# A transformer kernel on one Trainium2 core: queries and keys turned in pairs of heads, zero products in the attention's first rounds, and a raw place of its own for the last step of the input projection

## Chip, cores and metric

The kernel runs on one NeuronCore of one Trainium2 (trn2) chip. The metric is the device time of one execution in microseconds (us), lower is better.

## The reference, cut to what matters

Two stacked blocks over 256 tokens of width 1024, each with two layers. Only the first block's mixer is touched by the change; the rest runs after it and beside nothing of it.

```python
def first_block(...):
    h = layer_norm(x, emb_ln_g, emb_ln_b)
    for l in range(DEPTH):                                  # DEPTH = 2
        mix = hybrid_mixer(h, w_in[l], ...)
        h = layer_norm(ALPHA * h + mix, ...)
        xa = memory_cross_attention(h, mem, ...)
        h = layer_norm(ALPHA * h + xa, ...)
        f = swiglu(h, ...) if l % 2 == 0 else moe_swiglu(h, ...)
        h = layer_norm(ALPHA * h + f, ...)
    return h

def hybrid_mixer(h, w_in, ...):
    z = h @ w_in                     # 1024 x (1952 projected columns + 3072 gate columns)
    ya = neighborhood_attention(...) # 4 heads of 64, with a bias
    yb = blocked_attention(...)      # 8 query heads of 64 over 2 key heads
    yc = blocked_attention(...)      # 4 heads of 96 (64 + 32 with rotary angles)
    merged = gates[0] * (ya @ w_proj_a) + gates[1] * (yb @ w_proj_b) + gates[2] * (yc @ w_proj_c)
    return merged @ w_out
```

After the first block a second block of two layers follows, each with two feed-forward halves and an attention mixer. Everything is float32.

## The kernel before, in words

The program is written out engine by engine; the engines meet at semaphores, and each engine keeps its written order. SP issues nearly all weight loads, POOL the small ones (gains, biases, constants), ScalarE and VectorE split weights and activations, TensorE multiplies.

**Products.** A float32 product is made of three products of rounded parts: high by high, high by low, low by high (`three`, lines 618 to 620). A weight tile therefore passes through four stations. SP loads it raw. ScalarE makes the high part (`hi_cut`, line 2177), VectorE subtracts it from the raw tile for the low part (`lo_cut`, line 1300), and TensorE multiplies. All products run in *steps*: a step is 512 columns (or fewer) of a weight matrix with 1024 rows, for two tiles of 128 tokens. One step is 2 x 8 x 3 matmuls. The names of the phases and their numbers of steps stand in `PHASES`; the mixer of a layer has `in` (4 steps, the last only 416 columns wide), `gate` (6), `merge` (2) and `out` (2).

**Places.** High and low parts have two places each, by the step's parity, so a high cut of step s waits until TensorE has ended step s - 2. Raw tiles have one main place (`raw_gu`, two halves of 1 MB); the first step of some phases lies aside, in `projected` (`ASIDE`). `LAY_BEFORE[s]` is the step that had the same raw place before step s, and SP issues a half of step s only when VectorE has cut that half of `LAY_BEFORE[s]` low (`load_step`). So in one place load, high cut, low cut and the next load follow each other.

**Order on VectorE.** `vector_linear` cuts both low halves of step s + 1 first and then copies the two finished product tiles of step s out of their banks (line 1991, in the phase `in`). TensorE may begin a product tile only when the bank that it takes, that of two tiles before, has been read.

**Gates and preparation.** While TensorE multiplies the gate columns, VectorE and POOL prepare heads beside it: norms, rotary angles, the neighbourhood bias, the 96-wide heads. When all is ready, TensorE turns the first two heads' queries and keys halfway through the last gate step (`turn_first`).

**Attention.** `turn_heads` (TensorE), `vector_heads` and `scalar_heads` go through 21 rounds for 16 heads. In round i TensorE turns queries and keys of head i (L713; four turnings of 128 tokens by 64 or 96 columns: two for queries, two for keys), turns the softmax weights of head i - 4 (L744), multiplies queries by keys for head i - 2 (L618 to L620 with `down_hi`, `down_lo`) and weights by values for head i - 5 (L764). ScalarE copies turned queries and keys to `down_hi` and VectorE their rest to `down_lo`; these lie where the feed-forward keeps its down weights. VectorE takes the maximum, ScalarE the exponentials. In rounds 6 and 10 VectorE also cuts a half of a merge step (L1300). The first four heads carry a bias, which costs VectorE two more operations each. Turning means a matmul with the identity; the result lands in PSUM, banks 6 and 7 for queries and keys.

Of the kernel before, what the change touches and what calls it, by code (L numbers as in the profile page):

```python
# [9 lines left out]
P = 128  # L10
# [3 lines left out]
CH = 512  # L14
# [89 lines left out]
LOADED, LAY_BEFORE, _last = [0] * STEPS, [None] * STEPS, {True: None, False: None}  # L104
for _s in range(STEPS):
    LAY_BEFORE[_s] = _last[_s in ASIDE]
    LOADED[_s] = 1 + (0 if LAY_BEFORE[_s] is None else LOADED[LAY_BEFORE[_s]])
    _last[_s in ASIDE] = _s
# [26 lines left out]

_qk = []
for _name, _c in _heads:
    _qk.append((_name, {"memory": 2 * _c, "mix2": _c // 2}.get(_name[0], _c)))
# [39 lines left out]
def program(nc, A, C, out):  # L178
    ctx = ExitStack()
    with ctx:  # L180
# [10 lines left out]
        wl = sb("w_lo", [P, 2, KT, CH], F32R)  # L191
        dh = sb("down_hi", [P, 2, D], F32R)
        dl = sb("down_lo", [P, 2, D], F32R)
# [42 lines left out]

        SM = S[:, 2048:3072].rearrange("p (b t n) -> p b t n", b=2, t=2)
# [22 lines left out]
        def over(name, shape, offset, dt=F32R):  # L260
            return nc.alloc_sbuf_tensor_at(name, shape, dt, offset=offset)
        SEL_R = over("gather", [P, 2, NT, P], at_z + 8 * NT * D, F32)
# [29 lines left out]
        s_lda = [sem("raw_aside_first_half_loaded"), sem("raw_aside_second_half_loaded")]  # L292
        s_ldd = sem("raw_down_loaded")
# [91 lines left out]
        def lag_of(heads):  # L385
            return 1 if heads[0]["nk"] == 2 else 2

        def qk_at(heads, h, k):

            dk = slice(0, heads[h]["dk"])  # L390
            return (dk, h % 2, k) if lag_of(heads) == 1 else (dk, h % 3 // 2, h % 3 % 2)

        def rounds(heads):

            n, lag = len(heads), lag_of(heads)
            for i in range(n + lag + 3):
                yield i, [x if 0 <= x < n else None for x in (i, i - lag, i - lag - 2, i - lag - 3)]

        def raw_half(s, u):

            if s in ASIDE:
                return Z[:, u, 0:4 * CH].rearrange("p (k n) -> p k n", n=CH)
            return rawg[:, 4 * u:4 * u + 4, :]

        def loaded(s, u):

            return (s_lda if s in ASIDE else s_ld)[u], 32 * LOADED[s]
# [14 lines left out]
        def load_step(s, srcs):  # L422
            if s in LAST_SUMS:
                Y.wait_ge(s_av, LAST_SUMS[s])
            if s == STEP["in2", 0]:

                Y.wait_ge(passes[0]["sc"], 2 * EXPERTS)
            for u in range(2):
# [280 lines left out]
        def turn_head(a):  # L709
            d, b = mixer_heads[a], 6 + a % 2  # L710
            for j in range(2):
                for t in range(NT):
                    ins = T.transpose(bank[b][0:d["dk"], (2 * j + t) * P:(2 * j + t + 1) * P], (d["q"], d["k"])[j](t), ident[:, :])  # L713
            ins.then_inc(s_qkt, 1)

        def turn_first(l):

            T.wait_ge(s_ready, l + 1)
            turn_head(0)
            turn_head(1)  # L720
# [8 lines left out]
        def turn_heads(name, beside=()):  # L729
            heads, h0, n0 = HEADS[name[0]], HEAD[name], 16 * name[1]  # L730
            lag = lag_of(heads)
            pieces = iter(beside)
            for i, (a, b_, c_, d_) in rounds(heads):
                if a is not None and a >= 2:

                    T.wait_ge(s_qkl, n0 + a - 1)
                    turn_head(a)
# [8 lines left out]
                if b_ is not None:  # L746
                    d, b = heads[b_], b_ % 2
                    T.wait_ge(s_qkl, n0 + (b_ + 1) * d["nk"])
                    if b_ >= 2:
                        T.wait_ge(s_ex, h0 + b_ - 1)  # L750
                        T.wait_ge(s_max, h0 + b_ - 1)
                    for t in range(NT):
                        for k in range(d["nk"]):
                            x = qk_at(heads, b_, k)
                            q, kk = ([m[x][:, c0:c0 + SEQ] for m in (QKH, QKL)] for c0 in (0, SEQ))
                            ins = three(halves(b)[:, t, :], q, kk, t, k == 0, k == d["nk"] - 1)
# [485 lines left out]
        def tensor_engine():  # L1242
            T.wait_ge(s_ident, 16)
            turn_residual("emb", 0)
# [1446 lines left out]
```

## Time and profile before

| | us |
|---|---|
| three timed runs | 3026.62, 3001.99, 3026.67 (median 3026.62) |
| the profiled execution, its own time | 2995.43 |
| its span, first to last instruction | 2994.1 |
| TensorE busy in the span | 2878.2 (96%) |
| VectorE busy | 2055.2 (69%) |
| ScalarE busy | 1549.6 (52%) |
| mean granted TensorE clock | 0.991 of full speed |

Times in the rows below are microseconds from the span's start. PE is TensorE, PEld its weight load, DVE VectorE, ACT ScalarE, POOL GpSimd. A matmul's duration includes its pipeline, so the distance between two starts, not the duration, tells what one costs in a row of many. L numbers are lines of the kernel before.

### The profile page before, as it was taken

What the parts mean: (1) busy time and instruction counts of PE and PEld (TensorE: products, weight loads), DVE (VectorE), ACT (ScalarE), POOL (GpSimd) and SP (SyncE); (2) the same over time, 40 slices, a digit from 0 to 9 for tenths busy, and PEclk for the clock granted to TensorE, in tenths of its full rate; (3) what the DMA queues carried; (4) which work ended last, traced back from release to release, by engine and by line L of the source; (5) the groups of instructions that cost most, each with busy time, mean ns of one, the idle gap of its engine ahead of it and who ended that gap; (6) DMA issues with size and microseconds to landing.
All of it is one profiled execution on the core that took longest, in us unless ns stands there. A gap on an engine that the chain in (4) does not pass through costs nothing.

```text
span 2994.1 us, 36156 instructions
## 1 busy us (share of the span) xinstructions
PE 2878.2 (96%) x13789; PEld 2372.5 (79%) x13789; DVE 2055.2 (69%) x2735; ACT 1549.6 (52%) x1921; POOL 128.9 (4%) x137
## 2 busy tenths in 40 slices
PE   7999999899999999999999989999999999999999
PEld 5788788678777888888888868877778788777787
DVE  5687544567847888988898865577655545777644
ACT  3463344236335777777777643445454444355443
POOL 2100000110000000000000000010000000100000
PEclk9999999999999999999999999999999999999999
DMA  7435366362546999999999855443455556443553
GB/s 225 141 119 178 117 215 203 101 191 93 188 157 252 360 331 350 368 353 332 344 374 354 286 163 197 155 163 126 155 170 194 184 172 208 128 154 128 168 184 127
DMA packets 302403, 629.46 MB, mean 210 GB/s; under 512 B 19768, under 2 KB 136560, under 8 KB 302224
## 3 DMA queue, kind: packets, MB, share of 16 engines
q1 hardware_dynamic: 282384, 555.09, 53.1%
q10 hardware_dynamic: 15104, 58.20, 5.6%
q0 software_dynamic: 4736, 13.77, 2.1%
q8 instruction: 113, 1.85, 0.3%
q14 instruction: 66, 0.54, 0.1%
HBM read 625.94 MB, written 1.05 MB: 209 GB/s over the span
## 4 chain that ended last, share of the span: by engine, by line
PE 83%; DVE 9%; ACT 4%; DMA 2%; issue 1%; POOL 0%; SPq 0%; ACTq 0%; DVEq 0%
PE bank L618 22%; PE bank L620 21%; PE bank L619 21%; PE bank L806 9%; DVE w_lo L1300 4%; ACT w_hi L2177 2%; DMA raw_gu<-in_w_in 2%; PE bank L1051 1%; PE bank L764 1%; PE bank L959 1%; PE bank L968 1%; PE bank L817 1%; PE bank L1071 1%; ACT xT_hi L2206 1%; PE bank L683 0%
## 5 line engine op out<-in xcount | busy, mean ns | idle before, releaser
L618 PE MATMUL bank<-w_hi,xT_hi 128*128 128x512 f32 (+2 forms) x2544 | 1004.3, 395 | 55.4 <-DVE w_lo L1300 17.1
L620 PE MATMUL bank<-w_hi,xT_lo 128*128 128x512 f32 (+2 forms) x2544 | 982.1, 386 | 0.0
L619 PE MATMUL bank<-w_lo,xT_hi 128*128 128x512 f32 (+2 forms) x2544 | 980.9, 386 | 0.0
L1300 DVE TENSOR_TENSOR w_lo<-raw_gu,w_hi 128x2048 fp32r<-128x2048 f32 (+2 forms) x238 | 532.2, 2261 | 193.3 <-ACT w_hi L2177 192.0
L2177 ACT CAST w_hi<-raw_gu 128x2048 fp32r<-128x2048 f32 (+2 forms) x238 | 442.3, 1887 | 337.6 <-DMA raw_gu<-in_w_in 124.3
L618 PEld LDWEIGHTS bank<-w_hi,xT_hi 128*128 128x128 f32 x2544 | 481.4, 189 | 166.2 <-issue 33.8
L620 PEld LDWEIGHTS bank<-w_hi,xT_lo 128*128 128x128 f32 x2544 | 480.8, 189 | 97.5
L619 PEld LDWEIGHTS bank<-w_lo,xT_hi 128*128 128x128 f32 x2544 | 482.0, 189 | 89.6 <-issue 1.0
L1794 DVE TENSOR_TENSOR down_lo<-raw_down,down_hi 128x2048 fp32r<-128x2048 f32 x55 | 126.1, 2293 | 312.4 <-ACT down_hi L2382 312.4
L2382 ACT CAST down_hi<-raw_down 128x2048 fp32r<-128x2048 f32 x55 | 104.9, 1907 | 244.2 <-PE bank L806 242.0
L1850 DVE TENSOR_TENSOR w_lo<-gates,w_hi 128x1024 fp32r<-128x1024 f32 (+1 forms) x150 | 168.6, 1168 | 0.9 <-DVE row_params L1899 0.6
L1850 DVE TENSOR_TENSOR w_lo<-raw_gu,w_hi 128x1024 fp32r<-128x1024 f32 (+1 forms) x146 | 161.7, 1152 | 0.2
L2422 ACT CAST w_hi<-gates 128x1024 fp32r<-128x1024 f32 (+1 forms) x150 | 146.4, 1012 | 13.5 <-PE bank L620 12.9
L2422 ACT CAST w_hi<-raw_gu 128x1024 fp32r<-128x1024 f32 (+1 forms) x146 | 140.1, 1001 | 13.0 <-PE bank L620 12.5
L806 PE MATMUL bank<-down_hi,hiddenT_hi 128*128 128x512 f32 x440 | 136.3, 391 | 4.9 <-DVE hiddenT_lo L1815 4.9
L524 POOL TENSOR_TENSOR rstd<-sums,minus_half 128x1 f32<-128x1 f32 (+5 forms) x32 | 61.2, 1912 | 1793.6 <-DVE sums L1424 1363.9
L806 PE MATMUL bank<-down_lo,hiddenT_hi 128*128 128x512 f32 x440 | 136.2, 391 | 0.0
L806 PE MATMUL bank<-down_hi,hiddenT_lo 128*128 128x512 f32 x440 | 136.2, 391 | 0.0
L618 PE MATMUL bank<-w_hi,stretchT_hi 128*128 128x512 f32 x288 | 113.0, 392 | 0.0
L619 PE MATMUL bank<-w_lo,stretchT_hi 128*128 128x512 f32 x288 | 112.8, 392 | 0.0
L620 PE MATMUL bank<-w_hi,stretchT_lo 128*128 128x512 f32 x288 | 112.6, 391 | 0.0
L2377 ACT ACTIVATE scratch<-bank,rstd 128x256 f32<-128x256 f32 x88 | 41.5, 471 | 114.1 <-PE bank L620 111.4
(349 smaller groups left out, 3946.6 us busy)
## 6 DMA issues: line engine op xcount, KB each, us to landing
raw_gu<-in_w_in SPq DMA_DIRECT2D x152, 512.0 KB, 4.6
raw_down<-in_ffn_w_down ACTq DMA_DIRECT2D x55, 1024.0 KB, 4.9
raw_gu<-in_moe_w_gu SPq DMA_DIRECT2D x90, 512.0 KB, 7.5
gates<-in_moe_w_gu SPq DMA_DIRECT2D x82, 512.0 KB, 7.1
raw_gu<-in_ffn_w_gate SPq DMA_DIRECT2D x82, 512.0 KB, 4.5
raw_gu<-in_ffn_w_up SPq DMA_DIRECT2D x82, 512.0 KB, 5.5
gates<-in_moe_w_down SPq DMA_DIRECT2D x66, 512.0 KB, 6.2
raw_gu<-in_moe_w_down SPq DMA_DIRECT2D x48, 512.0 KB, 6.1
```

The source lines that it names most:

```text
L524: Q.tensor_tensor(rs[:, c0:c0 + width], ss[:, c0:c0 + width], mhalf[:, 0:width], ALU.pow).then_inc(s_root, 1)
L618: T.matmul(acc, ah[:, tok], bh, start=start, stop=False)
L619: T.matmul(acc, ah[:, tok], bl, start=False, stop=False)
L620: return T.matmul(acc, al[:, tok], bh, start=False, stop=stop)
L806: mm = T.matmul(bank[2 * t + m][:, :], x[:, k, tok], w[:, k, m * CH:(m + 1) * CH], start=i == 0 and k == 0 and x is hh and w is dh, stop=i ...
L1300: V.tensor_tensor(wl[:, par, 4 * u:4 * u + 4, 0:width], raw_half(s, u)[:, :, 0:width], wh[:, par, 4 * u:4 * u + 4, 0:width].bitcast(F32), ...
L1794: V.tensor_tensor(dl[:, :, :], rawd[:, :, :], dh[:, :, :].bitcast(F32), ALU.subtract).then_inc(s_lod, 1)
L1850: V.tensor_tensor(CUT_LO[p % CUT_RING][:, cs], RAW[p % RAW_RING][:, cs], CUT_HI[p % CUT_RING][:, cs].bitcast(F32), ALU.subtract).then_inc( ...
L2177: K.copy(wh[:, par, 4 * u:4 * u + 4, 0:width], raw_half(s, u)[:, :, 0:width]).then_inc(s_hi, 1)
L2377: K.activation(SG[:, t, :], bank[4 + t][:, 0:HCH], ACT.Silu, scale=scale).then_inc(s_si, 1)
L2382: K.copy(dh[:, :, :], rawd[:, :, :]).then_inc(s_hid, 1)
L2422: K.copy(CUT_HI[p % CUT_RING][:, cs], RAW[p % RAW_RING][:, cs]).then_inc(q["hi"], 1)
```

## The change

It has three parts, all in the mixer of the first block, in both layers.

1. **Raw places for the last step of `in`.** `SPARE` holds that step (one per layer). Its raw halves lie over `down_hi` and `down_lo`, which are free then. SP loads it without waiting for step 2's low cut; in layer 1 it waits for the last down product of layer 0's feed-forward. The gate steps' chain of raw places goes past it.
2. **Queries and keys two heads at a time.** A *unit* is two heads of 64, side by side in 128 rows, or one head of 96. Six pairs and four single heads make ten units where there were sixteen heads. The eight query heads over two key heads share keys: two pairs of heads use one turned pair of keys, in which the same key head stands twice (`PAIR_KEYS`, two new VectorE copies a layer). The scores read rows 0 to 63 or 64 to 127 of a unit.
3. **Zeros.** In rounds 2, 3, 4 and 5 TensorE multiplies zeros, 3, 2, 7 and 4 times, 512 columns of bf16 each, into a bank that is written afterwards.

TensorE also waits at its start until the zeros are set.

```diff
+SPARE = {STEP["in", l] + dict(PHASES)["in", l] - 1 for l in range(DEPTH)}
...
-    LAY_BEFORE[_s] = _last[_s in ASIDE]
+    _place = "aside" if _s in ASIDE else "spare" if _s in SPARE else "main"
+    LAY_BEFORE[_s] = _last.get(_place)
...
+        PAIR_KEYS = U[:, :, 768:768 + GQA_KV * P]
...
+        RAW_SPARE = [over(f"raw_spare{u}", [P, 4, CH], (at_dh, at_dl)[u], F32) for u in range(2)]
...
+        def unit_of(h):
+            return h // 2 if h < 2 * PAIRS else h - PAIRS
+        def unit_begun(a):
+            return None if a is None or (a < 2 * PAIRS and a % 2) else unit_of(a)
+        def unit_columns(u):
+            if u < 2:
+                return zc(AQ + u * P, P), zc(AK + u * P, P)
+            if u < PAIRS:
+                v = u - 2
+                q = zc(BQ + v * P, P)
+                return (q,) if v % 2 else (q, lambda t: PAIR_KEYS[:, t, v // 2 * P:(v // 2 + 1) * P])
+            h = u - PAIRS
+            return zc(QC + h * 96, 96), zc(KF + h * 96, 96)
...
+            if s == STEP["in", 1] + dict(PHASES)["in", 1] - 1:
+                Y.wait_ge(s_dn, SLOT["ffn", 0] + NFF)
...
+        ZEROS = {2: (3, 3), 3: (3, 2), 4: (3, 7), 5: (5, 4)}
+        def run_zeros(b, n):
+            for _ in range(n):
+                T.matmul(bank[b][:, :], zb[:, 0:P], zb[:, :], start=True, stop=True)
...
             for i, (a, b_, c_, d_) in rounds(heads):
-                if a is not None and a >= 2:
-                    T.wait_ge(s_qkl, n0 + a - 1)
-                    turn_head(a)
+                if i in ZEROS:
+                    run_zeros(*ZEROS[i])
+                u = unit_begun(a)
+                if u is not None and u >= 2:
+                    T.wait_ge(s_qkl, n0 + u - 1)
+                    turn_unit(u)
...
+                pairs = PAIR_KEYS[:, t, :].rearrange("p (h a d) -> p h a d", a=2, d=HD)
+                i = V.tensor_copy(pairs, heads3(Z[:, t, :], BK, GQA_KV).unsqueeze(2).to_broadcast([P, GQA_KV, 2, HD]))
```

In what follows, waits stand in brackets by the semaphore's name. On SP, in layer 0, the loads of `in` steps 2 (its second half), 3 and gate step 0 stood so before:

```order
L435 DMA raw_gu<-in_w_in 128x2x512 [waits w_lo_cut]
L435 DMA raw_gu<-in_w_in 128x2x512
L435 DMA raw_gu<-in_w_in 128x2x416 [waits w_lo_cut]
L435 DMA raw_gu<-in_w_in 128x2x416
L435 DMA raw_gu<-in_w_in 128x2x416 [waits w_lo_cut]
L435 DMA raw_gu<-in_w_in 128x2x416
L435 DMA raw_gu<-in_w_in 128x2x512 [waits w_lo_cut]
L435 DMA raw_gu<-in_w_in 128x2x512
```

and now:

```order
L477 DMA raw_gu<-in_w_in 128x2x512 [waits w_lo_cut]
L477 DMA raw_gu<-in_w_in 128x2x512
L477 DMA raw_spare_49<-in_w_in 128x2x416 x2
L477 DMA raw_spare_50<-in_w_in 128x2x416 x2
L477 DMA raw_gu<-in_w_in 128x2x512 [waits w_lo_cut]
L477 DMA raw_gu<-in_w_in 128x2x512
```

The load of step 3 has lost its two waits and goes to places of its own; the first wait behind it is that of gate step 0, which now asks for step 2's low cut.

On TensorE, the attention's round 3 and the beginning of round 4 before (`projected` holds queries and keys, `scratch` the softmax weights, `down_hi` and `down_lo` the turned queries and keys):

```order
L713 MATMUL bank<-ident,projected 64x128 [waits qk_lo_cut]
L713 MATMUL bank<-ident,projected 64x128 x3
L618 MATMUL bank<-down_hi 128x256 [waits qk_lo_cut]
L619 MATMUL bank<-down_lo,down_hi 128x256
L620 MATMUL bank<-down_hi,down_lo 128x256
L618 MATMUL bank<-down_hi 128x256
L619 MATMUL bank<-down_lo,down_hi 128x256
L620 MATMUL bank<-down_hi,down_lo 128x256
L713 MATMUL bank<-ident,projected 64x128 [waits qk_lo_cut]
L713 MATMUL bank<-ident,projected 64x128 x3
L744 MATMUL bank<-ident,scratch 128x128 [waits exponentials]
L744 MATMUL bank<-ident,scratch 128x128 x3
```

and now:

```order
L776 MATMUL bank<-zeros 128x512 x2
L660 MATMUL bank<-down_hi 128x256 [waits qk_lo_cut]
L661 MATMUL bank<-down_lo,down_hi 128x256
L662 MATMUL bank<-down_hi,down_lo 128x256
L660 MATMUL bank<-down_hi 128x256
L661 MATMUL bank<-down_lo,down_hi 128x256
L662 MATMUL bank<-down_hi,down_lo 128x256
L776 MATMUL bank<-zeros 128x512 x7
L755 MATMUL bank<-ident,projected 128x128 [waits qk_lo_cut]
L755 MATMUL bank<-ident,projected 128x128
L755 MATMUL bank<-ident,token_scratch 128x128 x2
L794 MATMUL bank<-ident,scratch 128x128 [waits exponentials]
```

The turnings of heads 3 and 4 have gone, two and seven zero products stand there, and the four turnings of round 4 are now those of a pair (its keys come from `token_scratch`).

On TensorE, from the value products of round 6 into round 7, before:

```order
L764 MATMUL bank<-projected,scratch 128x64 [waits weights_kept]
L764 MATMUL bank<-projected,scratch 128x64 x3
L713 MATMUL bank<-ident,projected 64x128 [waits qk_lo_cut]
L713 MATMUL bank<-ident,projected 64x128 x3
L744 MATMUL bank<-ident,scratch 128x128 [waits weights_kept,exponentials]
L744 MATMUL bank<-ident,scratch 128x128 x3
```

and now:

```order
L812 MATMUL bank<-projected,scratch 128x64 [waits weights_kept]
L812 MATMUL bank<-projected,scratch 128x64 x3
L794 MATMUL bank<-ident,scratch 128x128 [waits weights_kept,exponentials]
L794 MATMUL bank<-ident,scratch 128x128 x3
L660 MATMUL bank<-down_hi 128x256 [waits max_ready,exponentials,qk_lo_cut]
```

Round 7 begins no unit, so its weights' turning follows the value products directly.

## Rows read from the trace of the kernel before

**Rows 1.** Page, part 4: the chain that ended last, by engine.

```profile
PE 83%; DVE 9%; ACT 4%; DMA 2%; issue 1%; POOL 0%; SPq 0%; ACTq 0%; DVEq 0%
```

**Rows 2.** Waits of TensorE, whole span: us in total, times, longest us.

```profile
PE bank L618 <- DVE projected L1991: 12.8, 4, 5.0
```

**Rows 3.** Timeline of PE, layer 0, `in`: start us, us, engine, line, operation.

```profile
55.84 0.39 PE L620 MATMUL bank<-w_hi,xT_lo 128*128 128x512 f32 x1
61.26 0.72 PE L618 MATMUL bank<-w_hi,xT_hi 128*128 128x416 f32 x1 [5.03 <-DVE projected L1991]
...
72.86 0.35 PE L620 MATMUL bank<-w_hi,xT_lo 128*128 128x416 f32 x1
73.05 0.39 PE L618 MATMUL bank<-w_hi,xT_hi 128*128 128x512 f32 x1
```

**Rows 4.** Timeline of ACT, layer 0: high cuts of step 3.

```profile
48.67 1.59 ACT L2177 CAST w_hi<-raw_gu 128x1664 fp32r<-128x1664 f32 x1 [4.94 <-DMA raw_gu<-in_w_in]
57.10 1.58 ACT L2177 CAST w_hi<-raw_gu 128x1664 fp32r<-128x1664 f32 x1 [6.85 <-DMA raw_gu<-in_w_in]
```

**Rows 5.** Timeline of DVE, layer 0: low cuts of steps 2 and 3, copies of step 2.

```profile
41.95 4.50 DVE L1300 TENSOR_TENSOR w_lo<-raw_gu,w_hi 128x2048 fp32r<-128x2048 f32 x2 [1.31 <-ACT w_hi L2177]
...
58.71 1.89 DVE L1300 TENSOR_TENSOR w_lo<-raw_gu,w_hi 128x1664 fp32r<-128x1664 f32 x1 [6.54 <-ACT w_hi L2177]
60.52 1.28 DVE L1991 COPY projected<-bank 128x512 f32<-128x512 f32 x2
```

**Rows 6.** Stretches: us, busy by engine, then PEclk, DMA share, GB/s.

```profile
64.00:66.00 2.00, 2.00 (x8) 1.91 (x7) 0.59 (x1) 0.25 (x1) 0.00 (x0) 0.50 0.79 230
608.00:612.00 4.00, 1.20 (x6) 0.82 (x5) 3.09 (x3) 1.25 (x2) 0.00 (x0) 1.00 0.68 217
```

**Rows 7.** Timelines of ACT and PE, layer 1, `in`, step 3.

```profile
607.01 1.59 ACT L2177 CAST w_hi<-raw_gu 128x1664 fp32r<-128x1664 f32 x1 [4.59 <-DMA raw_gu<-in_w_in]
...
611.17 0.46 PE L618 MATMUL bank<-w_hi,xT_hi 128*128 128x416 f32 x1 [2.81 <-DVE projected L1991]
```

**Rows 8.** Timeline of PE, layer 0: first turnings, then rounds 2 to 7.

```profile
146.68 1.04 PE L713 MATMUL bank<-ident,projected 128*64 128x128 f32 x8
...
150.30 0.60 PE L713 MATMUL bank<-ident,projected 128*64 128x128 f32 x4
...
151.73 0.63 PE L713 MATMUL bank<-ident,projected 128*64 128x128 f32 x4
...
154.16 0.63 PE L713 MATMUL bank<-ident,projected 128*64 128x128 f32 x4 [0.90 <-DVE down_lo L1623]
154.70 0.66 PE L744 MATMUL bank<-ident,scratch 128*128 128x128 f32 x4
...
156.33 0.63 PE L713 MATMUL bank<-ident,projected 128*64 128x128 f32 x4
...
159.31 0.60 PE L713 MATMUL bank<-ident,projected 128*64 128x128 f32 x4
159.75 0.60 PE L744 MATMUL bank<-ident,scratch 128*128 128x128 f32 x4
...
162.12 0.60 PE L713 MATMUL bank<-ident,projected 128*64 128x128 f32 x4
```

**Rows 9.** Timeline of ACT, layer 0: the end of head 0's exponentials.

```profile
154.46 0.19 ACT L2270 ACTIVATION_READ_ACCUMULATOR scratch<-scratch,rstd 128x1 f32 x1
```

**Rows 10.** Timeline of DVE, layer 0: last copy of the preparation, merge's cut in round 6.

```profile
144.69 0.22 DVE L1541 COPY projected<-projected 128x128 f32<-128x128 f32 x1
...
163.51 2.27 DVE L1300 TENSOR_TENSOR w_lo<-raw_gu,w_hi 128x2048 fp32r<-128x2048 f32 x1
```

**Rows 11.** Timeline of PE, layer 0: the small fp32 products of the 96-wide heads.

```profile
135.46 1.02 PE L790 MATMUL bank<-scratch 128*128 128x512 f32 x2
136.32 1.45 PE L789 MATMUL bank<-scratch 128*128 128x384 f32 x4
```

## Prediction before the run

> **What bounds the kernel now.** I read the chain of waits first: TensorE holds 83% of it [rows 1], so time is won only where TensorE stands still, runs at its lower clock, or does work that can go. Next the waits of TensorE over the whole span: 12.8 us in four waits put down to VectorE's L1991, the copy that empties a product bank in the `in` phase [rows 2]. The timeline shows the longest: after step 2 of `in` in layer 0 TensorE stops at 55.84 and begins step 3 at 61.26 [rows 3].
>
> The copy is only the last link. It runs at 60.52 on VectorE, behind a low cut of step 3 at 58.71 [rows 5], whose high cut began at 57.10, 6.85 us idle until a DMA landed [rows 4]. That DMA is the second half of step 3. It shares one raw place with step 2, so SP could not issue it before step 2's second low cut ended (41.95 + 4.50 = 46.45 [rows 5]); it then took 10.65 us. VectorE empties banks in program order, after the cuts of the next step, and so a late raw half held up copies that were ready. The stop also costs clock: at 64 to 66 us the granted clock is 0.50, the lower level of 1.2 GHz [rows 6]. Layer 1 has the same stop, 2.81 us, again behind a DMA-bound cut at 607.01 [rows 7]; there the clock stayed 1.00 [rows 6].
>
> In the attention TensorE is nearly full. I call a round Rn by the head whose queries and keys it could begin. From R6 on four turnings (L713) open each round, 2.81 us start to start (159.31 to 162.12 [rows 8]); only R4 shows a wait, 0.90.
>
> **The change part by part.** *Raw places of their own for step 3.* The load is issued right behind step 2's, which waits for the low cut of step 1. That cut is long past, since step 2 itself was already being cut at 41.95 [rows 5]. High cut and low cut of step 3 then wait for TensorE to end step 1 only, some 10 us before its end of step 2. Step 3 should start one matmul after 55.84, at 56.07. It has 48 matmuls of 416 columns, 0.19 us each at full clock (72.86 to 73.05 [rows 3]): 9.1 us, so gate step 0 starts at 65.2, not 73.05. That is **-7.9 us**: 5.2 of standing and 2.7 of low clock (11.79 between 61.26 and 73.05, less 9.1).
>
> What is late next? Gate step 0 takes over the main place, its second half issued at 46.45. Priced as the half that it replaces (10.65 us, by 1024 to 832 KB: 13.1) it lands at 59.6; a high cut of 1.90 and a low cut of about 2.3 end at 63.9, and TensorE wants it 12 matmuls of 0.227 into that step, at 67.9. Four microseconds of cover; if the landing slips past 63.6 it eats the gain. The rest of the gate phase hangs on TensorE's own steps, so the shift should last. In layer 1 the stop of 2.81 goes: **-2.8 us**. At worst, when the gate half is late in the same way, it gives nothing. SP's new wait there is for the feed-forward's last down product; behind it in the queue stands gate step 0, which itself waits for a low cut that comes later, so I price the wait at nothing.
>
> *Pairs.* Before, 14 rounds of each layer turn four tiles. After, the six rounds R6 to R11 turn 2, 0, 4, 0, 2 and 0. Four turnings take 0.44 (159.31 to 159.75 [rows 8]); the 128-row turning L744 shows the same busy time, so I take 0.11 a piece at any width. 24 pieces become 8: -1.76 us a layer. R12 to R15 keep their four. This counts fully if TensorE still sets the pace, and for nothing if VectorE does. VectorE drops every other low cut of queries and keys and has one bump of 2.27 at 163.51 [rows 10]. By the new round lengths (2.59, 2.37, 2.81) the exponentials behind that bump are due within 0.2 us of their use, against a stall of that size before. I take -1.7.
>
> *Zeros.* Sixteen matmuls of 512 columns a layer: 3, 2, 7 and 4 in R2 to R5. The trace of before has no such matmul in bf16. From below I take a turning, 0.11; from above a full fp32 one of 512 columns, 0.43 (135.46 to 136.32, two [rows 11]); nearest in length are the weight products, 0.227 start to start, which I use. R2 was 1.43 (150.30 to 151.73), of it 0.54 turnings: now 3 x 0.227 + 0.89 = 1.57. R3: 1.34. R4 then starts at 153.21; seven zeros and four turnings bring it to 155.34. Head 0's exponentials, done at 154.65 before [rows 9], come 0.14 later and no longer bind. The weights' turning L744 moves from 154.70 to 155.34, and R5 (2.98 less 0.54, plus 0.91) puts R6 at 160.3 instead of 159.31: +1.0 a layer. At 0.11 it is -0.4, at 0.43 it is +4.2. Pairs and zeros: **-0.7 a layer, -1.5 in all** (ends -4.5 and +8.4, the latter with the pairs worth nothing).
>
> For a bf16 matmul of 512 columns the Trainium skill (TensorE: Matmul & The Clock Gate, "Wait — 56ns, not 53.3ns?") gives 215.7 ns start to start. No run here shows it yet; by it the sixteen cost 0.2 us less a layer, and the total below would be 0.4 lower.
>
> Another rule speaks on the turnings. Before, they filled 64 columns of the array and the weights' turnings beside them 128. The Trainium skill (TensorEngine Tiling (Array Packing), Key Properties) says that a change of tiling mode drains the engine, which would make each removed group worth more than its own pieces. The row disagrees: L744 starts 0.44 behind four 64-column turnings at 159.31, which is 0.11 each with nothing between [rows 8]. I add nothing for it; 0.1 us at each of the twelve rounds concerned would be 1.2 a layer more.
>
> *Smaller edits.* Two copies of 128x256 a layer lengthen VectorE's preparation by about 0.3 each; it ended at 144.69 + 0.22 [rows 10] against its use at 146.68 [rows 8], so 1.8 us of cover hides 0.6. If that were gone it would cost 0.6. TensorE's wait for the cleared zeros at the start ends long before its first turning. Fewer casts on ScalarE are off the path.
>
> **Sum.** -7.9 - 2.8 - 1.5 = -12.2 us against the profiled execution's own 2995.43 (span 2994.1): 2983.2. The three timed runs have a median of 3026.62, with 3001.99 the lowest; the profiled one is 31 below the median. The edits sit in stretches that nothing there ties to that difference, so I subtract the same: **3014.4**, 0.4% less, inside the 1% that a measurement of this kernel can tell from no change.
>
> **The rivals.** *The spread of the runs.* Two timed runs lie at 3026.6, one 24.6 lower, twice my sum. If the median of the new runs falls beside the lowest, it reads 3001.99 - 12.2 = 2989.8, over 1% faster, with the same mechanism. For it: one run in three and the profiled one are low. Against: the median was high.
>
> *The gate half lands late.* Step 3 is early, but gate step 0 now meets the small bias loads that made step 3's half take 10.65 us. A landing at 67.5 would put 3.9 back in layer 0, and the same in layer 1 its 2.8: total -5.5, 3021.1. Against it stand four microseconds of cover.
>
> *Attention turns dearer.* VectorE sets the pace in R6 to R11, so the pairs give nothing, and the zeros cost what they take: +1.0 a layer, total -8.7, 3017.9; with zeros at 0.43, +8.4 - 10.7 = -2.3, 3024.3.
>
> *The clock falls in the attention.* With fewer turnings TensorE waits for softmax in the rounds without any, and the granted clock drops to 0.50 as it did behind the stop at 55.84 [rows 6]. R6 to the last value product is some 38 us; at half speed 15 us of it, over both layers, costs what the rest saves. Each layer wholly at the lower level adds about 32, and the two are alike: 3078, slower. Against: at 611.17 a stop of 2.81 left the clock alone [rows 6, 7], and my longest new wait is 0.2.
>
> **How the numbers follow.** Forecast 0.55; spread 0.15; late gate half 0.08; dearer attention 0.15; clock 0.05; rest 0.02. The likeliest gives 3014. The range runs from the lowest run with the larger gain (3001.99 - 15.2 = 2987, the profiled run lying lower still, so 2984) up to the unhelped median, 3028. Faster by over 1% needs 2996 or less: the spread, 0.15. Slower by over 1% is the clock rival and part of the rest, 0.05. Within 1%: 0.80.
>
> **What would show it.** Right: step 3 of `in` starts within 0.3 us of step 2's end in both layers, the clock is 1.00 from 56 on, gate step 0 starts near 65 in layer 0, the sixteen zeros take 3.4 to 3.7 us a layer, rounds R7, R9 and R11 take 2.4. Wrong: a wait on a raw half in gate step 0, idle time of a microsecond in R7 to R11, a granted clock under 1.00 between 150 and 200, or an attention over 1 us longer than before.

## Result and the profile after

| | before | changed |
|---|---|---|
| median, 12 executions each on one chip, us | 3001.52 | 2979.61 |
| lowest to highest | 2994.43 to 3026.67 | 2976.74 to 2985.76 |
| profiled execution, own time / span | 2995.43 / 2994.1 | 2979.41 / 2978.0 |
| TensorE busy, us | 2878.2 | 2874.3 |
| granted clock, mean | 0.991 | 0.992 |

The ratio is 0.9913, with a 95% interval of 0.9885 to 0.9942: 0.9% faster, where 0.4% was forecast, and the time lies under the range. The spans of the profiled executions differ by 16.1 us (forecast 12.2), the medians by 21.9. The other thing to see is the spread: five of the twelve executions before lie between 3010 and 3027, while all twelve after lie within 9 us. Most of this study is about those five.

The chain of the changed kernel (page, part 4), which answers to [rows 1]:

```profile
PE 85%; DVE 9%; ACT 3%; issue 1%; DMA 1%; POOL 0%; ACTq 0%; SPq 0%; DVEq 0%
```

Waits of TensorE behind the copy of a product bank, L2033 in the changed kernel, which answers to [rows 2]:

```profile
PE bank L660 <- DVE projected L2033: 4.9, 2, 2.8
```

Four waits have become two. The two left (2.79 at 33.57, 2.16 at 573.90) belong to an earlier step of `in` and stood there before. PE's timeline at the end of step 2, and from step 3 into gate step 0 in layer 0, against [rows 3]:

```profile
56.84 0.39 PE L662 MATMUL bank<-w_hi,xT_lo 128*128 128x512 f32 x1
57.07 0.35 PE L660 MATMUL bank<-w_hi,xT_hi 128*128 128x416 f32 x1
...
65.84 0.35 PE L662 MATMUL bank<-w_hi,xT_lo 128*128 128x416 f32 x1
66.03 0.39 PE L660 MATMUL bank<-w_hi,xT_hi 128*128 128x512 f32 x1
```

Step 3 follows step 2 after 0.23 us, without a wait, and lasts 8.96 us. Before, it was 17.2 us from the end of step 2 to gate step 0, now 9.2. ScalarE's high cuts, against [rows 4]:

```profile
46.44 3.08 ACT L2219 CAST w_hi<-raw_spare 128x1664 fp32r<-128x1664 f32 x2 [1.72 <-PE bank L662]
57.32 1.91 ACT L2219 CAST w_hi<-raw_gu 128x2048 fp32r<-128x2048 f32 x1 [7.80 <-PE bank L662]
59.69 1.92 ACT L2219 CAST w_hi<-raw_gu 128x2048 fp32r<-128x2048 f32 x1 [0.46 <-DMA raw_gu<-in_w_in]
```

Both halves of step 3 are cut one behind the other, and the idle time ahead of them now ends with TensorE, not with a DMA. The last row is the gate half that takes over the main place: its high cut waits 0.46 us for the landing, at 59.7. The same two windows of time as in [rows 6] (the second holds gate products now, not step 3), with the same columns (busy of PE, PEld, DVE, ACT, POOL, then PEclk, DMA share, GB/s):

```profile
64.00:66.00 2.00, 2.00 (x12) 2.00 (x11) 0.43 (x1) 0.00 (x0) 0.00 (x0) 1.00 1.05 397
608.00:612.00 4.00, 4.00 (x19) 3.32 (x18) 2.29 (x1) 2.00 (x2) 0.00 (x0) 1.00 0.28 105
```

In the attention of layer 0 the first turnings, some zeros, and the openings of rounds 4, 6, 7, 8, 9, 10, 11 and 12 on PE, against [rows 8]:

```profile
138.35 1.03 PE L755 MATMUL bank<-ident,projected 128*128 128x128 f32 x8
...
145.06 1.68 PE L776 MATMUL bank<-zeros 128*128 128x512 bf16 x7
146.59 0.38 PE L755 MATMUL bank<-ident,projected 128*128 128x128 f32 x2
...
151.71 0.39 PE L755 MATMUL bank<-ident,projected 128*128 128x128 f32 x2
...
154.31 0.61 PE L794 MATMUL bank<-ident,scratch 128*128 128x128 f32 x4
...
156.69 0.39 PE L755 MATMUL bank<-ident,projected 128*128 128x128 f32 x2
...
159.63 0.65 PE L794 MATMUL bank<-ident,scratch 128*128 128x128 f32 x4
...
162.05 0.39 PE L755 MATMUL bank<-ident,projected 128*128 128x128 f32 x2
...
164.64 0.61 PE L794 MATMUL bank<-ident,scratch 128*128 128x128 f32 x4
...
167.01 0.60 PE L755 MATMUL bank<-ident,projected 128*96 128x128 f32 x4
```

No row has a wait. Seven zeros take 1.53 us, 0.218 each. R6 to R12 are six rounds of 2.55 on average (15.30), against 17.09 before, where R12 begins in this row of the trace from which [rows 8] come:

```profile
176.40 0.27 PE L713 MATMUL bank<-ident,projected 128*96 128x128 f32 x1
```

The attention as a whole, from the first turnings to the first product of the merge phase, took 49.12 us (146.68 to 195.80) and takes 47.83 (138.35 to 186.18); this is the first merge product before and now:

```profile
195.80 0.48 PE L618 MATMUL bank<-w_hi,xT_hi 128*128 128x512 f32 x1
...
186.18 0.48 PE L660 MATMUL bank<-w_hi,xT_hi 128*128 128x512 f32 x1
```

Compared by the starts of TensorE's products in both traces, the 16.1 us come from here. At the end of step 2 the changed kernel is 1.0 us later: its clock first rises to 1.00 at 21.1 us, before at 19.3 (in further copies of the kernel before at 19.5 to 21.8). Then, in layer 0, step 3 gives -8.0, the gate steps behind it -1.3 and the attention -1.3; the rest of the layer costs 1.6, since the clock is 0.50 for 3.4 us at 359, which the profile of before does not have there (two further copies of that kernel do, at 366 and 368). In layer 1 the steps ahead of step 3 give -2.8: the profile of before had 10.2 us at 0.50 between 572 and 590, this one has 3.4. Step 3 gives -3.2, the gates -0.5, the attention -1.3, and what follows -0.3. So 15.6 us lie where the change acts, and most of what is left is clock that comes and goes from execution to execution.

### The profile page after: what moved, and what is told of

Read it like the earlier page. It is cut to its first block, busy times and chain, and to the rows that moved or that the text cites. A ratio compares the mean times of both kernels' runs of the same rounds, so it can differ in the third digit from the quotient of the medians.

```text
span 2978.0 us, 36065 instructions
## 1 busy us (share of the span) xinstructions
PE 2874.3 (97%) x13763; PEld 2368.8 (80%) x13765; DVE 2048.5 (69%) x2727; ACT 1543.2 (52%) x1909; POOL 126.8 (4%) x137
## 4 chain that ended last, share of the span: by engine, by line
PE 85%; DVE 9%; ACT 3%; issue 1%; DMA 1%; POOL 0%; ACTq 0%; SPq 0%; DVEq 0%
PE bank L660 22%; PE bank L662 22%; PE bank L661 22%; PE bank L854 9%; DVE w_lo L1350 4%; ACT w_hi L2219 2%; PE bank L1099 1%; PE bank L812 1%; PE bank L1007 1%; PE bank L1016 1%; PE bank L865 1%; PE bank L1119 1%; DMA raw_gu<-in_w_in 0%; PE bank L794 0%; PE bank L725 0%
## 5 line engine op out<-in xcount | busy, mean ns | idle before, releaser
L1350 DVE TENSOR_TENSOR w_lo<-raw_gu,w_hi 128x2048 fp32r<-128x2048 f32 (+1 forms) x234 | 524.5, 2267 | 165.3 <-ACT w_hi L2219 164.0
L2219 ACT CAST w_hi<-raw_gu 128x2048 fp32r<-128x2048 f32 (+1 forms) x234 | 436.0, 1893 | 317.3 <-DVE down_lo L1836 105.9
```

The costliest lines, as they stand in the source:

```text
L1350: V.tensor_tensor(wl[:, par, 4 * u:4 * u + 4, 0:width], raw_half(s, u)[:, :, 0:width], wh[:, par, 4 * u:4 * u + 4, 0:width].bitcast(F32), ...
L2219: K.copy(wh[:, par, 4 * u:4 * u + 4, 0:width], raw_half(s, u)[:, :, 0:width]).then_inc(s_hi, 1)
```

## The experiments

Two theories stood at the start. **A**: the raw places carry the gain, and the kernel's spread hangs on them or lies elsewhere. **B**: the spread is TensorE's clock falling in an attention of the first block in some executions, and the zeros hold it. Later ones, on how the zeros do it: **C**, they fill the time that TensorE stands in R4 and R5; **D**, any such products in the first rounds do; **E**, the attention's own work keeps the clock at 1.00 once it is there but does not bring it back; **F**, the clock falls again whenever the zeros end. Kernels of one group were timed beside the same executions of the kernel before.

**First group: the parts alone.** The kernel before had a median of 2996.80 here (25 executions, four of them at 3008 to 3023, the rest at 3000.5 or less).

*Raw places alone*, on the kernel before (the first hunks of the diff, nothing in the attention).

> The change's raw places alone; queries and keys by heads and no zeros, as before. All theories: the two stops before step 3 of in (5.0 and 2.8 us) are gone. Theory A (the raw places carry the gain, and the stops they remove, with the low clock behind them, also make the spread of before's runs): lowest run near 2984, all runs within 10 us, median 2981 to 2986. Theory B (the wide spread of before, 2994 to 3027, comes from a clock that falls in the attention in some executions, and the zeros hold it): lowest run near 2984, but several of the runs 20 to 30 us above it, median 2985 to 3012.

Measured: 2986.09, ratio 0.9962 (0.9933 to 0.9991). Ten of twelve executions lie at 2981 to 2989, two at 3005.7 and 3006.4 with a clock of 0.984 against 0.990 to 0.993. So the places give their 11 us and leave the upper executions in. In the trace layer 1 gains 3.2 us at this step (from the end of step 2 to gate step 0 12.43 us before, 9.19 now): the stop of [rows 7], 2.81, and 0.4 behind it.

*Pairs and zeros without the raw places.*

```diff
-SPARE = {STEP["in", l] + dict(PHASES)["in", l] - 1 for l in range(DEPTH)}
+SPARE = set()
```

> The change without the raw places: pairs and zeros only. Both stops before step 3 are back. Theory A: wide spread as before, 2992 to 3025, median near before's less 1.5 to 3. Theory B: narrow, 2989 to 2998, no run above 3005, median near 2992.

Measured: 2992.96, ratio 0.9983 (0.9966 to 1.0001), all twelve at 2990.4 to 2998.5. The lower group moves by 2 to 3 us only, but the upper one is gone. That is against A.

*Everything but the zeros.*

```diff
-        ZEROS = {2: (3, 3), 3: (3, 2), 4: (3, 7), 5: (5, 4)}
+        ZEROS = {}
```

> The change without the zero products: raw places and pairs. By the sum of the rows the zeros cost 3.4 us of TensorE a layer, of which they bring back what softmax would have made it wait. Theory A: 2975 to 2984, narrow, 0 to 4 us faster than the change. Theory B: the clock falls below 1.00 somewhere between 140 and 200 or 690 and 740 us in some executions: runs 20 to 40 us above the lowest, median equal to the change or slower by up to 1%.

Measured: 3020.03, ratio 1.0068 (1.0045 to 1.0092), every execution above 3015, clock 0.975 to 0.978. B had expected the fall in some executions; here it is in all of them. Without the zeros the change is slower than what it replaces. PE's timeline where rounds 4 and 5 turn their weights, layer 0 of this kernel:

```profile
147.96 0.65 PE L794 MATMUL bank<-ident,scratch 128*128 128x128 f32 x4 [1.96 <-ACT scratch L2312]
...
150.13 1.11 PE L794 MATMUL bank<-ident,scratch 128*128 128x128 f32 x4 [0.61 <-ACT scratch L2312]
```

Its stretches, TensorE alone (us, busy, PEclk, DMA share, GB/s):

```profile
150.00:160.00 10.00, 9.87 (x42) 0.50 0.01 2
160.00:180.00 20.00, 20.00 (x85) 0.50 0.16 53
180.00:200.00 20.00, 20.00 (x91) 0.50 0.16 53
200.00:210.00 10.00, 10.00 (x91) 0.97 0.01 2
```

TensorE waits 1.96 and 0.61 us for exponentials, the clock goes to 0.50 (1.2 GHz) between them, and there it stays for 51 us though TensorE is busy without a gap. Four turnings of weights read 0.65 before the fall and 1.11 after it. Layer 1 does the same. Against the kernel before, layer 0's attention loses 20.4 us here (-6.3 at its first turnings, +14.1 at its first merge product) and layer 1's 18.1 (+10.4 to +28.4).

*Pairs alone*, neither zeros nor raw places.

```diff
-SPARE = {STEP["in", l] + dict(PHASES)["in", l] - 1 for l in range(DEPTH)}
+SPARE = set()
...
-        ZEROS = {2: (3, 3), 3: (3, 2), 4: (3, 7), 5: (5, 4)}
+        ZEROS = {}
```

> The pairs alone: main raw place for step 3 as before, no zeros. Lowest run near 2991 (before less 3). Theory A: spread as before. Theory B: spread as before or wider, since TensorE waits longer in rounds 2 to 5 than with turnings by heads. If pairs alone already keep all runs within 10 us, both theories are wrong on the spread.

Measured: 3027.56, ratio 1.0104 (1.007 to 1.0137), with the same fall in both attentions of the trace. Neither theory had this: the lowest of the five executions is 3025.86, not near 2991, and they lie within 7.4 us, all at a clock of 0.974 to 0.977. By the clock the fall came in all 13 executions of the two kernels with pairs and no zeros. Pairs need the zeros; the raw places play no part in it.

**Second group: how many zeros, and where.** Kernel before: 2997.17 (35 executions).

*Raw places and zeros, heads one by one* (the pairs undone: `run_zeros` ahead of the old `turn_head`).

> Raw places and zeros, but queries and keys turned head by head as before. Theory B (the upper runs of before and of the raw places alone, 20 to 28 us above the rest, are executions in which the clock fell in one attention, and zeros prevent that): no run above 3000, all within 10 us, near 2986 to 2992 (raw places alone in their lower runs, 2981 to 2989, plus up to 2.5 us a layer for zeros that nothing hides now). Rival A2 (the upper runs have another cause, which pairs or chance took away): two or more of twelve runs 20 us above the lowest.

Measured: 2986.64, ratio 0.994 (0.9911 to 0.9969), twelve executions at 2983.9 to 2991.8. No upper execution here either, where the raw places without zeros had two: B. The pairs are worth the other 7 us, compared over two groups; in the traces 3.4 us of it lie in layer 0's attention (47.83 against 51.19; 1.8 in R6 to R11, and twelve turnings fewer in R2 to R5 at 0.11, 1.3), and as much in layer 1's.

*Zeros in rounds 2 and 3 only.*

```diff
-        ZEROS = {2: (3, 3), 3: (3, 2), 4: (3, 7), 5: (5, 4)}
+        ZEROS = {2: (3, 3), 3: (3, 2)}
```

> The change with zeros in rounds 2 and 3 only (five a layer); TensorE's wait of about 2 us for head 0's exponentials in round 4 stays empty. Theory C (the standing in rounds 4 and 5 lets the clock fall): falls as without any zeros, 3012 to 3026, low clock from about 150 to 200 us. Rival D (any addition of full-width products in the first rounds holds the clock): 2975 to 2986, clock 1.00.

Measured: 3006.99, ratio 1.0004 (0.9971 to 1.0038), in two groups of six: 2996.0 to 2998.6 with a clock of 0.984 to 0.986, and 3015.4 to 3020.7 with 0.977 to 0.980. The profiled one belongs to the first (2998.32), and its trace shows what that means. PE's timeline in layer 0 and in layer 1:

```profile
146.59 0.66 PE L794 MATMUL bank<-ident,scratch 128*128 128x128 f32 x4 [0.86 <-ACT scratch L2312]
148.76 0.66 PE L794 MATMUL bank<-ident,scratch 128*128 128x128 f32 x4 [0.62 <-ACT scratch L2312]
...
685.23 0.66 PE L794 MATMUL bank<-ident,scratch 128*128 128x128 f32 x4 [0.87 <-ACT scratch L2312]
687.41 1.07 PE L794 MATMUL bank<-ident,scratch 128*128 128x128 f32 x4 [0.62 <-ACT scratch L2312]
```

The same waits stand in both layers, 0.86 and 0.62. In layer 0 the turnings go on at 0.66, in layer 1 the clock falls (1.07) and is 0.50 for 44 us. So neither C (every attention falls) nor D (none does) has it right. One fallen attention is a clock of 0.985, two are 0.978, and 17 to 20 us lie between.

*Zeros in round 4 only.*

```diff
-        ZEROS = {2: (3, 3), 3: (3, 2), 4: (3, 7), 5: (5, 4)}
+        ZEROS = {4: (3, 7)}
```

> The change with the seven zeros of round 4 only. Theory C: they fill most of the wait, the clock holds in most executions, 2974 to 2985, at best 1 us a layer under the change. Rival D: nine fewer full-width products, the clock falls in a good part of the executions, runs of 3000 and more.

Measured: 2999.26 (2981.0 to 3019.4), ratio 0.9978 (0.9941 to 1.0015). Executions with no fall (two at 2981 and 2983), with one (five, clock 0.983 or 0.984) and with two (four, 0.976 to 0.979) stand side by side; one, at 2990.9 and 0.987, lies between. The profiled one has two. Its first attention:

```profile
145.00:150.00 5.00, 3.89 (x28) 1.00 0.00 0
150.00:160.00 10.00, 10.00 (x46) 0.52 0.01 2
160.00:180.00 20.00, 20.00 (x86) 0.50 0.18 62
...
190.00:200.00 10.00, 10.00 (x87) 0.93 0.01 2
```

This kernel did not fill the time as C supposed: with R2 and R3 shorter, TensorE still waits 0.49 in R4 and 0.62 in R5. So C in its narrow form, that filling R4 is enough, has fallen, and the standing itself has not been cleared: in the order of the standing left in R4 and R5 (0.90 before, 1.11 here, 1.48 with R2 and R3 filled, 2.57 with none) the clock falls in few attentions, in about half, in three of four, and in all (counted by each execution's clock). The kernels with pairs stand in the same order by the number of their zeros (16, 7, 5 and none), so these runs do not tell the standing from the number.

*No zeros in rounds 2 to 5, but 32 in round 8, ahead of its value products.*

```diff
-        ZEROS = {2: (3, 3), 3: (3, 2), 4: (3, 7), 5: (5, 4)}
+        ZEROS, BURST = {}, {8: 32}
...
                     T.wait_ge(s_pk, h0 + d_ + 1)
                     at(T, s_av_out, h0 + d_ - 1 if d_ >= 2 else 0)
+                    run_zeros(4 + b, BURST.get(i, 0))
```

> Pairs and raw places, no zeros in rounds 2 to 5, but 32 zero products in round 8 before its value products. The clock falls near 150 as without zeros. Theory E (once up, the attention's own mix holds it, as it does in the change; once down, it can't lift it): back to 1.00 during the burst and 1.00 until the merge, low stretch about 15 to 20 us instead of 48 to 51, time 3000 to 3012 with 7 to 14 us a layer of burst in it. Rival F (the mix can't hold it either): it falls again after the burst, low for most of 150 to 210, 3030 to 3050.

Measured: 3012.37, ratio 1.0036 (1.0007 to 1.0065). Stretches, TensorE alone:

```profile
160.00:168.00 8.00, 7.68 (x33) 0.50 0.36 132
168.00:172.00 4.00, 3.98 (x12) 0.61 0.00 0
172.00:180.00 8.00, 8.00 (x52) 1.00 0.00 0
```

The clock falls at 150.7 as without zeros; the burst begins at 168.02, the clock is 1.00 from 171 on and stays so to the end of the attention. E holds for this kernel, and F has fallen. The low stretch is 20.5 us where it was 51, and the burst costs its own time; the median is just above the 3012 that E allowed.

**Third group: the kernel before itself, the zeros alone, and zeros elsewhere.** Kernel before: 2995.87 (21 executions, five above 3010).

*The kernel before, traced again* (no edit), to find an upper execution.

> The kernel before, unchanged, for one more trace: its executions lie in a lower group (2988 to 3003, clock 0.988 to 0.993) and an upper one (3004 to 3029, clock 0.978 to 0.989), about one in three in the upper. Theory B (the upper executions are those in which the clock falls in an attention of the first block): a trace with a time above 3010 shows one or two stretches of 0.50, 40 to 51 us long, that begin within 5 us of 153 to 158 or of 713 to 718, and one below 3003 shows none. Theory A (the spread lies elsewhere): a trace above 3010 shows its extra low clock somewhere else.

This copy (2990.80) and the second (2995.28) fell in the lower group, and their attentions are at 1.00 throughout. Four more followed:

> The kernel before, unchanged, for one more trace. Theory B: a time above 3010 comes with stretches of 0.50, 40 to 51 us long, beginning within 5 us of 153 to 158 or of 713 to 718 (one for about 3015, two for about 3025); a time below 3003 with none. Theory A: a time above 3010 has its extra low clock or its longer waits elsewhere.

Copies three to five (2994.95, 2995.81, 3003.13) have no fall in an attention either. The sixth took 3013.53, at a clock of 0.985. PE's timeline of it at round 4 of layer 0 and of layer 1:

```profile
154.95 0.63 PE L713 MATMUL bank<-ident,projected 128*64 128x128 f32 x4 [0.90 <-DVE down_lo L1623]
...
702.88 0.92 PE L713 MATMUL bank<-ident,projected 128*64 128x128 f32 x4 [0.90 <-DVE down_lo L1623]
```

Its stretches, TensorE alone:

```profile
155.00:165.00 10.00, 9.93 (x74) 1.00 0.01 2
697.00:702.00 5.00, 4.99 (x30) 1.00 0.00 0
702.00:712.00 10.00, 9.12 (x40) 0.55 0.01 2
712.00:722.00 10.00, 10.00 (x44) 0.50 0.03 4
722.00:732.00 10.00, 10.00 (x75) 0.92 0.28 103
732.00:742.00 10.00, 9.97 (x80) 1.00 0.30 106
```

Behind the same wait of 0.90 the clock stays in layer 0 and falls in layer 1, for 20.5 us. That is B's place, and the very wait that [rows 8] show for R4; the stretch is shorter than expected (40 to 51 us), and it starts 5 us ahead of the earliest bound given. The clock comes back at 723.6, in the middle of the rounds and without any zeros: with four turnings in each round E's second half does not hold in this trace, with pairs it does (51 us in the kernel without zeros). Over this attention the execution loses 8.7 us against the profile of before, less than half of what a fall costs behind pairs (20.4 and 18.1 in the kernel without zeros). Its other 9.4 are spread, 3.5 ahead of that attention and 6.0 behind it: one fall explains half of this execution's distance, not all of it. The clocks of all executions say more of the spread as a whole. Over the 81 of the kernel before in the three groups, the 20 above 3007 average 3019.7 us at a clock of 0.982, the other 61 2995.3 at 0.991. The time that is missing at full clock, span times one less the clock, is 54 us in the upper ones and 26 in the lower, 28 apart for 24.4 us of distance: the clock accounts for all of it. Where in the program an upper execution loses it, only this one trace shows.

*The zeros alone*, on the kernel before.

> The zeros alone, on the kernel before. Theory B: the upper executions are gone, all below 3004, clock 0.988 or more; the median is that of the kernel before's lower group plus the price of sixteen zeros a layer (0.7 to 1.9 us), 2995 to 2999, so nearly the same median as before with a narrow range. Theory A: a third of the executions stays above 3005.

Measured: 3000.26, ratio 0.9991 (0.9961 to 1.0021), twelve executions at 2995.9 to 3006.8, clock 0.988 or more. The upper executions are gone again, but the median is 4 us above that of the kernel before, and three executions lie above the 3004 expected: beside the old turnings the zeros cost more than the 0.7 to 1.9 us that I gave them. In the trace the attention takes 51.18 us a layer where it took 49.12, 2.06 more, which over two layers is the 4 us. So alone they take at the median what they save at the top.

*More zeros*: the changed kernel with 68 more in ten places of layer 1 and the start of the second block, where TensorE stands and the clock is 0.50 afterwards.

```diff
             for t in range(NT):
+                if t:
+                    run_zeros(5, 4)
                 turn_residual(("ln1", 1), t)
+                run_zeros(5, (6, 2)[t])
                 tensor_scores(t)
+            run_zeros(5, 7)
             tensor_route()
+            run_zeros(5, 5)
             for h in range(2):
                 tensor_gather(passes[0], 0, h)
+            run_zeros(5, 6)
...
+                if (e, t) == (EXPERTS - 1, 0):
+                    run_zeros(7, 8)
...
+            run_zeros(7, 15)
             turn_residual(("half", 0, 0), 0)
+            run_zeros(5, 7)
...
+                    if name == ("half", 0, 0):
+                        run_zeros(5, 8)
                     turn_residual(columns, 1)
```

> The changed kernel with 68 more zero products in ten places of layer 1 where TensorE stands and the clock is 0.50 afterwards: around the router's scores and the gather (0.50 from 901.6 for 13.7 us) and between the experts' last products and the second block's first step (0.50 from 1710.5 for 13.7 us and from 1727.6 for 3.4). Each group is as long as the wait that it fills, less a little, by 0.218 us a piece. If products of zeros hold the clock wherever TensorE stands (B carried over): both stretches go, the gather's 6.17 us become about 3.5, the scores' 3.4 about 1.8, the 39 products and turnings of 1711 to 1731 lose 5 to 6 us: 2970 to 2975 median, ratio to before 0.988 to 0.991, clock 0.995 or more. If standing in small pieces is not what lowers the clock there, or if these stretches are set by VectorE: 2979 to 2984.

Measured: 2976.83 (2973.9 to 2980.1), ratio 0.9919 (0.9888 to 0.9951), clock 0.995 or 0.996. Stretches of the changed kernel, TensorE alone:

```profile
905.00:915.00 10.00, 7.15 (x33) 0.50 0.25 66
...
1712.00:1720.00 8.00, 2.49 (x10) 0.50 0.01 2
1720.00:1728.00 8.00, 6.12 (x21) 0.71 0.43 131
```

and of this one:

```profile
905.00:915.00 10.00, 9.84 (x54) 0.76 0.44 157
...
1712.00:1720.00 8.00, 7.37 (x38) 1.00 0.00 0
1720.00:1728.00 8.00, 5.68 (x28) 1.00 0.55 167
```

The second place is at full clock now, the first for half of its time, and the traces differ by only 1 to 1.5 us at each: much of these stretches is TensorE waiting for VectorE's residual and routing, and a faster TensorE waits longer (2.31 us at 1723.98, for the same rows 1.87 in the changed kernel). A median 2.8 us under that of the changed kernel, from another group with the ratio no lower, is no gain shown; the median lies between what the two theories gave. In these two places a better clock was worth little, since TensorE did not set the end.

## Why the prediction was right and wrong

**Raw places: right.** "Step 3 should start one matmul after 55.84": it starts 0.23 us behind step 2. The term of -7.9 measured -8.0 (17.2 less 9.2), and layer 1's -2.8 measured -3.2 (12.4 less 9.2), in the changed kernel as with the raw places alone. The gate half was to land at 59.6 and did at 59.7, with the cover as reckoned, so *the gate half lands late* fell. In layer 0 the gate phase behind it gave 1.3 us more that were not in the sum; the raw places alone show the same (1.5). In layer 1 that was 0.5, and nothing with the raw places alone.

**Pairs: right in mechanism and size.** R6 to R12 lost 1.79 us a layer (sum 1.76, taken 1.7). No round there waits, so *attention turns dearer* fell, and a group of turnings costs its pieces and no more, as the row had it. (The lower end for pairs and zeros was mis-added: -0.4 and -1.7 make -4.2 for two layers, not -4.5.)

**Zeros: their price right, their worth missed.** They cost 0.218 us each. The Trainium skill (TensorE: Matmul & The Clock Gate, "Wait — 56ns, not 53.3ns?") gives 0.2157, and the trace agrees. R2 to R6 came out at +0.73 us a layer (151.71 against 159.31 less the 8.33 by which the gates end earlier), predicted +1.0. The whole attention came out at -1.3 a layer against the -0.7 of the sum. But I bounded the zeros as work only. What they are worth stood in no term: without them the same change is 40 us slower (3020.03 against 2979.61, two groups), and the forecast's sign would have been wrong.

**The clock: a rival with the right mechanism, set aside by the wrong row.** "With fewer turnings TensorE waits for softmax in the rounds without any, and the granted clock drops to 0.50" is what the kernels without zeros do, at 38 us for both layers, where I had 32 for each. I set it aside since "a stop of 2.81 left the clock alone" at 611.17, and since my longest new wait was 0.2. The second reason held only because the zeros filled that time. The first was one execution's luck. In four of six further copies of the kernel before, the clock went to 0.50 behind this very stop, in the second copy so:

```profile
607.58 0.46 PE L618 MATMUL bank<-w_hi,xT_hi 128*128 128x416 f32 x1 [2.59 <-DVE projected L1991]
...
608.00:612.00 4.00, 4.00 (x16) 0.61 0.83 259
```

The stops of the four were 2.59, 3.43, 3.59 and 3.79 us; behind 1.53 and 2.92 in the other two, and 2.81 in the profile of before, it stayed at 1.00. And among short products much less can be enough: a wait of 0.90 at 702.88 in one execution, while the same wait at 154.95 was not.

**The step that failed** is in the sum: "The edits sit in stretches that nothing there ties to that difference, so I subtract the same", from a median of 3026.62. The forecast is 34.8 us too high, and 25.1 of that is this median alone: twelve executions of the kernel before have 3001.52. They fall into a lower group (2984 to 3006 in the three groups) and an upper one (20 of 81 above 3007), and a median of three had drawn two of the upper. That was bad luck of the draw, but a profile 31 us below the median was a sign of it. The other 9.7 us are the difference, 12.2 forecast and 21.9 measured. The traces differ by 16.1: gate phases, attention and step 3 of layer 1 gave more than their terms. The rest, 5.8 us, is about what the median of before stands above its profile (6.1), and this the change takes away: one edit did sit there. No upper execution is among the 48 of the four kernels with all sixteen zeros (the changed one, without raw places, without pairs, zeros alone), all at a clock of 0.988 or more, with the attentions of the four traces at 1.00 throughout; the raw places without zeros had two of twelve. That the upper executions are attention falls is traced once in the kernel before and counted by the clock in two kernels with part of the zeros. *The spread of the runs*, the rival at 2989.8, was nearer, 10 us off, and right that the median of three was a poor base; but it left the new runs to chance, and it is the change that ends the upper group. In the changed kernel profile and median agree (2979.41 and 2979.61), because no upper executions are left; in the kernel before they were 31 us apart when I subtracted.

**What stays open.** Why the same wait lets the clock fall in one execution and not in the next, and whether the zeros hold it because TensorE no longer stands or because of what they are: every kernel that held it in all executions has no wait in R4 and R5, and none held it so with one. The upper executions also lose clock outside the attention, in the one trace half of their time. Whether all of the 20 have a fall in an attention is not shown.

## What to carry to other kernels

Before a difference is subtracted from a median, look whether the runs fall into groups, and ask which edit touches what divides them; the granted clock listed with each run tells more of it than one profile can. A stop that leaves the clock alone in one trace is no sign that it always does: read the same stop in several. A change that takes small work out of TensorE's queue can uncover waits that the work had hidden, and a lost clock can cost many times the work saved (here 38 us against some 6, the 28 turnings a layer that the pairs save at 0.11): price the filler by what happens without it. Filler paid here where TensorE set the end; where it waited for another engine, a higher clock became a longer wait.

## What the runs showed of the hardware

In the kernel without zeros a busy TensorE stayed at the lower level: 20.00 of 20.00 us busy at 0.50, twice in a row, through turnings, score products and value products. The Trainium skill (TensorE: Matmul & The Clock Gate, "Why this matters for your kernels") names idle gaps between bursts as what lowers the clock, and continuous work as what raises it. Here the falls in the attention came behind waits of 0.5 to 2 us among short products. With pairs, work without a gap did not raise the clock until round 8's zeros came, or the rounds of the 96-wide heads; in the kernel before it came back after 20.5 us among the 64-wide ones. The rows decide.

The clock in an attention is not a function of the program alone: with identical waits it stays in one layer and falls in the other of the same execution, in the kernel before (0.90 twice) as with the zeros of rounds 2 and 3 (0.86 or 0.87, and 0.62, twice). A kernel can sit on this edge, and then its times come in steps, here some 17 to 20 us with pairs and 8.7 in the one fall traced without.
